# Pool-map outputs in PSUM banks 4 to 7, the layer norm one weight group later, four more groups cast to halves

### What does this kernel compute?

```python
h = rmsnorm(x, norm_mix)
conv_val, conv_gate, pool_in, gate_a, gate_b = split(h @ w_in + b_in)
u = causal_dwconv(conv_val * sigmoid(conv_gate), conv_dw_w, conv_dw_b)      # 31 taps
ya = silu(layernorm(u, conv_ln_g, conv_ln_b)) @ conv_w_out
# 4 channel groups, trailing means over 2/4/8/16 positions minus the token, a map per group
yb = concat([pooled[g] @ pool_w[g] for g in range(4)]) * pool_scale
x = x + (sigmoid(gate_a) * ya + sigmoid(gate_b) * yb) @ mix_w_out
a, g = split(causal_dwconv(rmsnorm(x, norm_ffn) @ ffn_w_up, ffn_dw_w, ffn_dw_b))   # 3 taps
out = rmsnorm(x + (gelu(a) * g) @ ffn_w_down, norm_final)
```

### What does the change do?

The outputs of the pool maps move from the common turn of banks to banks 4 to 7, and the a outputs to banks 0 to 3. Everything of the layer norm (mean, difference, squares, variance, deviation, SiLU, halves of z) is put one group later. p6, p7, a0 and a1 become split. High halves are made 10 groups ahead, and low halves 8, but not before b7 and p2. In VectorE's step the difference of the layer norm and the scaled pool maps now stand ahead of the pooled subtraction and of `lows`. The first tiles of banks 6 and 7 wait for the statistics that were there.

```diff
-NATIVE = [AT[kind, c] for kind in "bp" for c in range(KT)] + [AT["x", c] for c in range(KT // 2)] + [AT["a", 0], AT["a", 1], AT["u", 5]] + ...
+NATIVE = [AT[kind, c] for kind in "b" for c in range(KT)] + [AT["p", c] for c in range(6)] + [AT["x", c] for c in range(KT // 2)] + [AT["u", 5]] + ...
-HI_AHEAD, LO_AHEAD = 9, 7
+HI_AHEAD, LO_AHEAD = 10, 8
-MEAN_BEFORE = AT["p", 0]
-DIFF_AT = AT["p", 1]
-SQUARE_AT = AT["p", 1]
-VAR_BEFORE = AT["p", 5]
-STD_AT = AT["p", 5]
-INV_AT = AT["p", 5]
-SWISH_AT = [AT["p", 6], AT["p", 7], AT["a", 0]]
-Z_AT = [AT["a", c] for c in (1, 2, 3, 4)]
+MEAN_BEFORE = AT["p", 1]
+DIFF_AT = AT["p", 2]
+SQUARE_AT = AT["p", 2]
+VAR_BEFORE = AT["p", 6]
+STD_AT = AT["p", 6]
+INV_AT = AT["p", 6]
+FIRST_HI, FIRST_LO = AT["b", KT - 1], AT["p", 2]
+SWISH_AT = [AT["p", 7], AT["a", 0], AT["a", 1]]
+Z_AT = [AT["a", c] for c in (2, 3, 4, 5)]
...
-    _hi = max(_hi, _g - lead(_g, HI_AHEAD, 3), SPLIT[_i - RING] + 1 if _i >= RING else _hi)
-    _lo = max(_lo, _g - lead(_g, LO_AHEAD, 3) + (_g > FFN_FROM + 6), _hi)
+    _hi = max(_hi, FIRST_HI, _g - lead(_g, HI_AHEAD, 3), SPLIT[_i - RING] + 1 if _i >= RING else _hi)
+    _lo = max(_lo, FIRST_LO, _g - lead(_g, LO_AHEAD, 3) + (_g > FFN_FROM + 6), _hi)
...
-BANK_OF = {o: i % 6 for i, o in enumerate(OUTS)}
+BANK_OF = {o: {"w": 4 + o[1], "a": o[1] % 4}.get(o[0], i % 6) for i, o in enumerate(OUTS)}
...
             for n, (kind, c) in enumerate(GROUPS[:MIX_FROM]):     # VectorE
+                if n == DIFF_AT: ...         # moved here from below lows(n)
+                if n in YB_AT: ...           # moved here from below INV_AT
                 if n in POOLED_AT: ...       # waits for the window sums
                 lows(n)
...
                 if n == INV_AT: ...          # reciprocal and scaling, still below lows(n)
...
                 for q in (2 * c, 2 * c + 1):                      # TensorE, pool maps
-                    pe.wait_ge(*evicted(before_in_bank((kind, q))))
+                    before = before_in_bank((kind, q))
+                    if before:
+                        pe.wait_ge(*evicted(before))
+                    else:
+                        pe.wait_ge(ln_std, 1)
+                        pe.wait_ge(ln_d, len(HALVES))
```

More of the change, by code:

```diff
@@ L64 @@
 NATIVE_DOWNS = [c for c in range(FT - 2) if c % 2 == 0 or c in (7, 13)]
-NATIVE = [AT[kind, c] for kind in "bp" for c in range(KT)] + [AT["x", c] for c in range(KT // 2)] + [AT["a", 0], AT["a", 1], AT["u", 5]] + [AT["d", c] for c in NATIVE_DOWNS]
+NATIVE = [AT[kind, c] for kind in "b" for c in range(KT)] + [AT["p", c] for c in range(6)] + [AT["x", c] for c in range(KT // 2)] + [AT["u", 5]] + [AT["d", c] for c in NATIVE_DOWNS]
 SPLIT = [n for n, (kind, c) in enumerate(GROUPS) if kind in "bpaoxud" and n not in NATIVE]
@@ L373, in _ @@
                     if k0 == 0:
-                        act.wait_ge(group_done, AT["a", 1] + 1)
+                        act.wait_ge(group_done, AT["p", 5] + 1)
                     act.wait_ge(z_done, k1)
@@ L518, in _ @@
             for n, (kind, c) in enumerate(GROUPS[:MIX_FROM]):
+                if n == DIFF_AT:
+                    vec.wait_ge(ln_mean, 1)
+                    for k0, k1 in HALVES:
+                        vec.tensor_tensor(acc[:, k0:k1, :], acc[:, k0:k1, :], over_tiles(bank(STAT_BANK, 0, N), k1 - k0),
+                                          ALU.subtract).then_inc(ln_d, 1)
+                if n in YB_AT:
+                    for m in range(*HALVES[YB_AT.index(n)]):
+                        vec.wait_ge(group_done, AT["w", m // (KT // 2)] + 1)
+                        vec.wait_ge(sgb_done, m + 1)
+                        vec.scalar_tensor_tensor(sgb[:, m, :], place(("w", m // 2), N, m % 2 * N), par1("scale", m),
+                                                 sgb[:, m, :], ALU.mult, ALU.mult).then_inc(yb_done, 1)
                 if n in POOLED_AT:
@@ L541, in _ @@
                         vec.tensor_reduce(acc[:, m, :], conv[m % CONV_BUFS], mybir.AxisListType.X, ALU.add).then_inc(added, 1)
[L542 to L547, removed]
                 if n == INV_AT:
@@ L553, in _ @@
                         vec.tensor_tensor(acc[:, k0:k1, :], acc[:, k0:k1, :], over_tiles(rstd[:, 0:N], k1 - k0), ALU.mult).then_inc(ln_n, 1)
[L554 to L560, removed]
                 if n in Z_AT:
```

### What does the profiler show before the change?

One profiled execution on the slowest core, in us unless ns is written; L12 is line 12 of the kernel. 1 busy time (PEld: TensorE's weight loads), 2 busy tenths in 40 slices (PEclk: granted clock), 3 DMA queues, 4 the chain that ended last, 5 costly groups with the idle time before them and its releaser, 6 DMA issues.

```text
span 230.8 us, 5840 instructions; the slowest of 8 cores (228.5 to 230.8 us)
## 1 busy us (share of the span) xinstructions
PE 216.0 (94%) x2296; PEld 192.9 (84%) x2304; DVE 187.3 (81%) x267; ACT 167.2 (72%) x354; POOL 101.6 (44%) x81
## 2 busy tenths in 40 slices
PE   8899999999899999399999999999999999999990
PEld 8899999999899999299998897787688677767740
DVE  0289999998626989925898889999997997899972
ACT  5187989898159999218569698779677776786773
POOL 0018999999059930013365015641454223334320
PEclk9999999999999999769999999999999999999997
DMA  7899999999999999999999999999999999994002
GB/s 148 269 326 325 339 329 340 333 280 315 314 339 336 328 333 332 331 263 326 329 343 342 328 337 325 289 307 340 337 323 329 347 318 283 323 332 161 3 0 91
DMA packets 18746, 67.45 MB, mean 292 GB/s; under 512 B 2080, under 2 KB 2080, under 8 KB 18720
## 3 DMA queue, kind: packets, MB, share of 16 engines
q1 hardware_dynamic: 18720, 67.09, 90.0%
HBM read 66.56 MB, written 0.52 MB: 291 GB/s over the span
## 4 chain that ended last, share of the span: by engine, by line
PE 47%; DVE 28%; DMA 12%; ACT 9%; issue 2%; SPq 0%; DVEq 0%; ACTq 0%
PE ps L748 20%; DVE w_lo L497 18%; DMA raw<-in_stream 12%; PE ps L751 7%; PE ps L753 6%; PE ps L752 6%; PE ps L765 5%; DVE shared L626 5%; ACT w_hi L323 3%; ACT shared L369 1%; PE ps L762 1%; PE ps L763 1%; ACT shared L454 1%; DVE shared L582 1%; DVE shared L580 1%
## 5 line engine op out<-in xcount | busy, mean ns | idle before, releaser
L497 DVE TENSOR_TENSOR w_lo<-raw,w_hi 128x1024 bf16<-128x1024 f32 x71 | 88.8, 1266 | 6.8 <-ACT w_hi L323 6.8
L323 ACT ACTIVATE w_hi<-raw 128x1024 bf16<-128x1024 f32 x71 | 74.2, 1047 | 3.2 <-DMA raw<-in_stream 3.2
L751 PE MATMUL ps<-h_lo,w_hi 128*128 128x130 bf16 x368 | 64.2, 220 | 2.0 <-DVE w_lo L497 1.2
L748 PE MATMUL ps<-xg,raw 128*128 128x160 f32 (+2 forms) x512 | 64.7, 289 | 0.0
L748 PEld LDWEIGHTS ps<-xg,raw 128*128 128x128 f32 x512 | 64.4, 190 | 0.0
L753 PE MATMUL ps<-h_hi,w_lo 128*128 128x130 bf16 x368 | 64.1, 219 | 0.0
L752 PE MATMUL ps<-h_hi,w_hi 128*128 128x130 bf16 x368 | 64.1, 219 | 0.0
L724 POOL TENSOR_TENSOR shared<-shared 128x128 f32<-128x128 f32 x22 | 26.4, 1202 | 57.7 <-DVE shared L626 29.8
L686 POOL TENSOR_TENSOR shared<-glu,par 128x2470 f32<-128x2470 f32 x8 | 38.1, 4809 | 16.8 <-DVE glu L531 16.8
L751 PEld LDWEIGHTS ps<-h_lo,w_hi 128*128 128x128 bf16 x368 | 35.7, 97 | 8.6 <-DVE w_lo L497 5.3
L752 PEld LDWEIGHTS ps<-h_hi,w_hi 128*128 128x128 bf16 x368 | 35.9, 98 | 3.8 <-issue 3.6
(11 more groups left out here) (114 smaller groups left out, 281.0 us busy)
## 6 DMA issues: line engine op xcount, KB each, us to landing
raw<-in_stream SPq DMA_DIRECT2D x124, 512.0 KB, 15.6
glu<-in_gain SPq DMA_DIRECT2D x1, 512.0 KB, 15.2
out<-sg SPq DMA_DIRECT2D x2, 256.0 KB, 2.3
head<-in_x SPq DMA_DIRECT2D x1, 352.0 KB, 3.6
par<-in_par SPq DMA_DIRECT2D x1, 328.0 KB, 10.6
head<-in_x SPq DMA_DIRECT2D x1, 320.0 KB, 5.7
```

The costliest lines, as they stand in the source:

```text
L323: act.activation(half_of(w_hi, n), raw_of(n), ACT.Copy).then_inc(hi_done, 1)
L497: vec.tensor_tensor(half_of(w_lo, m), raw_of(m), half_of(w_hi, m), ALU.subtract).then_inc(lo_done, 1)
L748: return nc.tensor.matmul(dst, raw_of(n)[:, j * P:(j + 1) * P], x[0], start=start, stop=stop, skip_group_check=shared)
L751: nc.tensor.matmul(dst, hi, x_lo, start=start, stop=False, skip_group_check=shared)
```

### How long did it take before?

| | |
|---|---|
| device time, median of 2 runs | 232.56 us (231.79 to 233.32) |
| profiled execution, time / span | 232.55 us / 230.8 us |
| busy: TensorE, VectorE, ScalarE, GpSimd | 216.0, 187.3, 167.2, 101.6 us |
| longest wait of TensorE | 3.9 us, up to 96.43 us, at o0 |
| five native p groups on TensorE | 10.10 us from 60.65 us, 2.0 us each |
| p5 to p7, a0 and a1 (native) on TensorE | 9.70 us from 71.03 us |
| a2 to a6 (split) on TensorE | 80.73 to 87.37 us, 1.33 us each |
| x0, the first native mix group, starts | 110.16 us |
| VectorE: reciprocal, scaling of both halves | 0.97 us at 74.35, 2.14 us at 75.35 |
| ScalarE: change of function table | 1.28 us each |

### What happened to the run time?

Change in run time: +0.94%.

The changed kernel takes 235.08 us (median of 13 runs, 233.31 to 237.11) against 232.55 us: the ratio is 1.0094, 95% interval 1.0066 to 1.0121. It is slower by about 2.2 us.

What follows compares the result with a forecast made beforehand. The prediction took TensorE to bound the stretch, busy 216.0 of 230.8 us. It summed 232.6 plus 1.5 (later x0) minus 0.5 (mix stage) to 233.6 us, range 228.0 to 238.5 us.

Steps and rivals of the forecast that it cites:

- The offer: TensorE up to x0: o0's wait, the lower clock behind it and split-group savings, some 9 us offered by the change.
- o0's wait of 3.9 us: TensorE, to 96.43 us, for the bank of the last pool map; new banks and earlier scaling remove it.
- some 3.5 us of clock: TensorE behind o0's wait: clock at 0.53 and 0.79, costing about 2.4 plus 1.1 us more, removed by the change.
- split groups save 2.3 us: TensorE, the four new split groups: 0.5 to 0.7 us saved each, 2.3 us in all.
- The delay of the layer norm: ScalarE casts up to a3 before the squares, which start at 69.7 instead of 63.1 us; first scaling ends near 82.6, not 76.4.
- The window sum itself: GpSimd's first window sum, 6.0 us long, ends near 78.9 instead of 74.2 us.
- the wait at a1: TensorE, done with a0 at 78.3, waits about 5.9 us for p7's eviction at 84.2; the clock falls as before.
- the second wait as a microsecond: ScalarE's table changes between SiLU and the sigmoids of a0 and a1, 2.6 us, hold a5 and a6 up about a microsecond.
- the prediction's own rival near 238 us: Evictions pacing a4 to a7 keep the clock low up to o0; no separate chance, slower by over 2% had 0.24.
- The sum: Whole kernel: 232.6 plus 1.5 for later x0 (111.7 instead of 110.2) minus 0.5 gives 233.6 us.
- half a microsecond: Mix stage: one low half less there gives back half a microsecond.

### Why was the prediction right on the time, and where its terms were off?

The forecast was 233.6 us, a little slower, in a range of 228.0 to 238.5 us; 235.08 us were measured, by the ratio 0.94% more than before.

**Main cause.** The layer norm was put one group later in the lists of the engines. There its reciprocal on VectorE stands behind the first pooled subtraction, which waits for a window sum of GpSimd, and that one stands behind the sums of squares; and the SiLU pieces on ScalarE fall between the sigmoids of a0 and a1, with two more changes of function table. With the layer norm alone put back, and everything else as changed, the ratio falls from 1.0094 to 0.9861 (0.9825 to 0.9897), 2.3% of the time of before or some 5.4 us, and the reciprocal moves from 80.0 to 74.4 us. Without the four more split groups and longer leads, but with the later layer norm, it falls only to 1.0039 (1.0011 to 1.0067). How the loss divides between the reciprocal's place and that of the SiLU is shown in part only, by the runs below; the reciprocal alone was not put back.

**The offer was real, but smaller than said.** The prediction said that o0's wait of 3.9 us and some 3.5 us of clock would go, and that split groups save 2.3 us, 9 us together. With the new banks and earlier scaling alone the kernel reached a ratio of 0.9802 (0.9750 to 0.9854), 4.6 us: o0 no longer waits, the clock stays full from 60 to 115 us, and x0 starts 4.3 us earlier. Of these, 2.7 us come ahead of o0, which starts at 93.77 instead of 96.43 us: less than the wait of 3.9 us, as a0 now waits 1.5 us for p6; and 1.7 us come between o0 and x0, which took 13.6 us before and take 11.9 there. The clock was thus priced too high: at full clock a split group of 130 columns takes 1.36 us (a2 to a6, 80.57 to 87.37 us before) and not the 1.33 us that were taken, so that the eight o groups take 10.9 us at least and the lower clock cost at most 2.7 us of the 13.6, not 3.5. The 2.3 us of the split groups were mis-sized too. By the starts of their matmuls p6 and p7 took 1.98 us each before and 1.52 after, and a0 1.79 and 1.36, which makes 1.8 us for the four if a1 is taken like a0. Nothing of that shows in the time: with banks, splits and early layer norm together the ratio is 0.9861, no better than 0.9802 (the intervals overlap), and there a0 and a1 waited 1.6 and 0.9 us.

**The delay of the layer norm came much as told.** Step by step, forecast and measured: squares end 70.8 and 70.4 us; sums of squares end 72.9 and 73.5; first window sum done 78.9 and 78.0; first scaling done 82.6 and 81.9; p7 out and a1 started 84.2 and 83.5; wait at a1 5.9 and 4.9 us, with the clock falling behind it. The window sum itself was mis-sized: 6.0 us were taken from before, 4.6 were measured from 73.4 to 78.0 us, with VectorE idle from 74.6 us on. A wait of 1.9 us ahead of p6, for the sums of squares, was not foreseen, and took as much off the wait at a1. That the wait at a1 came near its forecast is partly luck: the prediction had TensorE done with a0 at 78.3 us, which fits the end of a1 (80.6 us before, less 2.3), while a0 itself ended at 78.8 us before and, with three groups shorter, would have ended near 77.4; the unforeseen wait brought it to 78.5 us.

**The step that failed is the wait at a1 as the price, and the second wait as a microsecond.** The prediction let a5 and a6 be held up by about a microsecond. The chain that ended last goes through ScalarE to the eviction of a1 at 91.95 us, and a5 waited 2.0 us for it, after which the clock fell a second time (0.83 in 90 to 95 and 95 to 100 us). That goes part of the way to the prediction's own rival near 238 us, in which the evictions that pace a4 to a7 keep the clock low up to o0. With p7 evicted ahead of the SiLU, a1 waited no longer, and the kernel was no faster: ratio 1.0137 (1.0095 to 1.0179), with waits of 2.7 and 2.9 us at a4 and a5 on the slowest core. With SiLU in two steps of four instead of three steps, two table changes fewer, a5 did not wait and the ratio was 1.0025 (0.9996 to 1.0053). With the squares two steps earlier it was 1.0025 (0.9999 to 1.0051). Each of the last two takes about 1.6 us off, links of one chain.

**The sum.** x0 was forecast 1.5 us later and came 3.4 us later, at 113.4 instead of 110.0 us: o0 was near the forecast of 101 us (101.8), and o0 to x0 took 11.6 us instead of 10.7, eight times 1.36 and a wait of 0.6 us. What followed gave back 1.1 us on the profiled cores instead of half a microsecond. The span grew by 2.3 us where 1.0 us was forecast; the sign and the cause were right, but the larger give-back covered a part of the delay that was mis-sized, and that is luck. From x0 to the end of the slowest core's span the kernels take:

| kernel | x0, us | span, us | x0 to end, us |
|---|---|---|---|
| before | 110.0 | 230.8 | 120.8 |
| new banks alone | 105.7 | 226.3 | 120.6 |
| changed, without the more split groups and leads | 109.7 | 230.3 | 120.6 |
| changed | 113.4 | 233.1 | 119.7 |
| changed, squares early | 111.5 | 231.1 | 119.6 |
| changed, p7 out first | 115.4 | 235.3 | 119.9 |
| changed, SiLU in two steps | 111.2 | 231.1 | 119.9 |
| changed, layer norm put back | 105.3 | 224.8 | 119.5 |

The last column falls into two groups, 120.6 to 120.8 and 119.5 to 119.9 us. The lower one has the longer leads and the four more split groups, which no run takes apart, and neither goes with x0. So what the kernels differ by beyond that is decided ahead of x0; that the weight stream moved only 177 GB/s between 100 and 105 us after the change (269 before) cost nothing that shows behind it.

On the table change, the Trainium skill (ScalarE: Activation LUTs, What ACT_TABLE_LOAD costs) states about 1.28 us for the load and about 2.66 us with a drain. The load agrees with the trace, 1.28 us; the whole switch does not: SiLU ends at 85.50, the load begins at 85.52 and the sigmoid at 86.81 us, 1.31 us together, and here the measurement decides.

### What carries over to other kernels?

In engines that run fixed lists, moving a chain of operations "one step later" also moves it behind whatever else stands in that step: read from the list what each piece will stand behind, and from the trace when that ends. Follow the chain to the wait that ends last; taking away an earlier wait on the same chain (here a1's) only moves the idle time. Keep functions of one table together: one step of SiLU between two sigmoids cost two more table changes, 2.6 us of ScalarE, just where it held TensorE up. The Trainium skill (ScalarE: Activation LUTs, Rules for kernel authors) says to do all of one table set before switching; the run with SiLU in two steps agrees, 0.7% faster.

### What was not expected of the hardware?

- The clock does not follow from the length of TensorE's wait alone. Behind a wait of 4.89 us, to 83.54, it was at the lower level (matmuls of 130 columns 0.11 us apart) until 86.4 us and then at the higher (0.06 us apart); with SiLU in two steps, behind a wait of 5.28 us to 84.42, the window from 85 to 90 us was at 0.50 throughout. Behind a wait of only 1.96 us, to 92.46, the matmuls of the changed kernel went from 0.06 to 0.11 us apart again at 93.3 us, and behind a wait of 3.04 us, to 80.58, in the kernel without the more split groups, the window 80 to 85 us was granted 1.00. Why these differ stays open. The Trainium skill (TensorE: Matmul & The Clock Gate, Part 1: The HAM clock gate) has two levels, half and full, set by how busy TensorE has recently been; two spacings are what the trace shows, 0.11 and 0.06 us.
- VectorE's casts take 1.63 to 1.66 us while GpSimd makes window sums, and 1.22 us when it is idle. VectorE's timeline of the changed kernel:

```profile
78.43 1.66 DVE L498 TENSOR_TENSOR w_lo<-raw,w_hi 128x1024 bf16<-128x1024 f32 x1
...
85.66 1.63 DVE L498 TENSOR_TENSOR w_lo<-raw,w_hi 128x1024 bf16<-128x1024 f32 x1
...
91.01 1.22 DVE L498 TENSOR_TENSOR w_lo<-raw,w_hi 128x1024 bf16<-128x1024 f32 x1
```

GpSimd's window sums lie at 73.4 to 87.4 us. The Trainium skill (GPSIMD Engine Reference, 8. Key points) says that GpSimd shares its SBUF interfaces with VectorE, with contention where VectorE reads two SBUF inputs, as these casts do; the rows agree, with a third more time for the cast.
